# The first half's residual under the second half's output product, its sums of squares between the tiles, and x reloaded in halves

### Which function is being tuned?

```python
def _rms_norm(z, g):
    zf = z.astype(jnp.float32)
    zf = zf * lax.rsqrt(jnp.mean(zf * zf, axis=-1, keepdims=True) + RMS_EPS)
    return (zf * g.astype(jnp.float32)).astype(z.dtype)

def first_block(x, ...):
    h = x
    for l in range(DEPTH):
        mix = _token_mixer(_rms_norm(h, pre_mix_g[l]), ...)   # ends in: concat([y_a, y_b]) @ w_out
        h = h + _rms_norm(mix, post_mix_g[l])
        ffn = _channel_mixer(_rms_norm(h, pre_ffn_g[l]), w_up[l], ...)   # starts in: hn @ w_up
        h = h + _rms_norm(ffn, post_ffn_g[l])
    return h

def reference(x, ...):
    x = first_block(x, ...)
    return second_block(x, ...)
```

### Which lines change?

The sums of squares of the first half's output start behind its own fifth tile, not behind the second half's first (`SUMS_BEHIND`), and six of the eight of the second half run behind its tiles. VectorE runs six residual tiles of the first half among the second half's sums, not two (`EARLY`). The second norm's 16 sums all stand in the second half of the first up projection; before, the first half's stood in the first. ScalarE casts eight weight units there, not four, and in another order with the normalised values (`first_norms`). The second half of the stored output returns one weight unit earlier, and x returns in halves: tiles 5 to 7 early, 0 to 4 later. `square_index` gives the order of the squares in their four buffers.

```diff
@@ -110,7 +110,10 @@
 
 OUT_SUMS = (1, 2, 2, 2, 0)
 
-ROOT_AT = (2, 4)
+EARLY = (6, 5)
+
+SUMS_BEHIND = {(0, 4): [(0, 0)], (0, 5): [(0, 1)], (0, 6): [(0, 2)], (0, 7): [(0, 3)], (1, 0): [(0, 4), (0, 5)], (1, 1): [(0, 6), (0, 7)],
+               (1, 2): [(1, 0)], (1, 3): [(1, 1)], (1, 4): [(1, 2)], (1, 5): [(1, 3)], (1, 6): [(1, 4)], (1, 7): [(1, 5)]}
 GATES_EARLY = sum(c < GN_MEANS[0] for c in GATE_CHUNKS)
 GATE_STORED = GATES_EARLY - 4
 
@@ -138,7 +141,7 @@
 UNITS = U_IN2 + UNITS_IN2
 assert UNITS % 2 == 0
 
-OUT1_HIGHS = range(U_OUT1 + KT + 2, U_OUT1 + KT + 6)
+OUT1_HIGHS = range(U_OUT1 + KT + 2, U_FFN1 + 2)
 INVERSE_HIGHS = range(CONV1 + 6, UNITS_IN1 + 2)
 ACT_HIGHS = (0, 1) + tuple(INVERSE_HIGHS) + tuple(OUT1_HIGHS) + tuple(range(U_FFN1 + 2, U_IN2 + 2))
 
@@ -384,6 +387,10 @@
 
         half_sq, half_added, half_var, half_rs = sem("half_squared"), sem("half_added"), sem("half_var"), sem("half_rs")
         half_tile = [t[:, c] for t in (sq, sums) for c in (slice(0, HT), slice(HT, T))]
+
+        def square_index(q, b, m):
+
+            return 2 * KT + 2 * m + b if q == 1 else KT * (2 * q + b) + m
         setup_done = sem("setup_done")
 
         def steps(name, names, streams=1, offset=0):
@@ -638,10 +645,18 @@
                     swapped(bon[:, :, HT:], bon_scr, slice(0, NP), HALVES[1], bon_half_in)
                     swapped(gate[:, 0:GATE_STORED, HT:], gate_scr, slice(0, GATE_STORED), HALVES[1], gate_half_in)
                     sums_reload(0)
-                if k == KT + 4:
+                if k == KT + 3:
                     sums_reload(1)
+                    sp.wait_ge(*a_r.at(NCH - 1, "out", 1))
+                    sp.wait_ge(*d_r.at(NCH - 1, "s", 1))
+                    sp.wait_ge(*a_gt.at(2 * NP - 1, "ev"))
+                    for b in range(2):
+                        x_reload(range(5, KT), b)
+                if k == KT + 6:
+                    sp.wait_ge(*d_gl.at(2 * NP - 1, "lo"))
+                    x_reload(range(5), 0)
                 if k == KT + 7:
-                    x_reload()
+                    x_reload(range(5), 1)
 
             def sums_reload(b):
 
@@ -654,10 +669,11 @@
                     m = slice(KT // 2 * q, KT // 2 * q + KT // 2)
                     sp.dma_start(o1[:, m, HALVES[b]], o_scr[m, :, HALVES[b]].rearrange("m p t -> p m t")).then_inc(o_in[q], 16)
 
-            def x_reload():
-                sp.wait_ge(*d_gl.at(2 * NP - 1, "lo"))
-                for m in range(KT):
-                    sp.dma_start(h[:, m, :], x_in[m]).then_inc(x_ld[m], 16)
+            def x_reload(tiles, b):
+                for m in tiles:
+                    if b:
+                        sp.wait_ge(x_ld[m], 32)
+                    sp.dma_start(h[:, m, HALVES[b]], x_in[m][:, HALVES[b]]).then_inc(x_ld[m], 16)
 
             sp.dma_start(par[:], params).then_inc(par_in, 16)
             for m in range(KT):
@@ -1081,10 +1097,11 @@
 
             def half_sum(q, b, m):
 
-                pe.wait_ge(half_sq, KT * (2 * q + b) + m + 1)
+                i = square_index(q, b, m)
+                pe.wait_ge(half_sq, i + 1)
                 if m == 0:
                     pe.wait_ge(*(a_gl.at(2 * NP - 1, "ln"), (half_var, b + 1), d_f_last.at((0, KT + 2)[b], "add"), d_f_last.at(2 * KT - 1, "add"))[q])
-                mm(ps[1 + b][:, HT:] if q == 2 else ps[3][:, HALVES[b]], ptile("ones"), half_tile[m % 4], start=m == 0, stop=m == KT - 1).then_inc(half_added, 1)
+                mm(ps[1 + b][:, HT:] if q == 2 else ps[3][:, HALVES[b]], ptile("ones"), half_tile[i % 4], start=m == 0, stop=m == KT - 1).then_inc(half_added, 1)
 
             for b in range(2):
 
@@ -1100,11 +1117,8 @@
                             ins = mm(out1_bank(m), w[n % 2][:, NP * (m % 2) + k, :], x[:, k, HALVES[b]],
                                      start=k + j == 0, stop=k == NP - 1 and j == 2)
                     ins.then_inc(*((w_used, 1) if m % 2 else p_o1.inc("m")))
-                    if b and m < NP:
-                        for k in (2 * m, 2 * m + 1):
-                            half_sum(0, 0, k)
-            for m in range(KT):
-                half_sum(0, 1, m)
+                    for c, k in SUMS_BEHIND.get((b, m), ()):
+                        half_sum(0, c, k)
 
 
             def up1(p, n, s):
@@ -1130,27 +1144,30 @@
                                 ins = mm(ps[2 + m % 2][:, c], w[u % 2][:, 4 * t + g, :], x[:, b, c], start=t + q == 0, stop=t == 1 and q == 2)
                     ins.then_inc(w_used if g == 3 else dn1, 1)
 
-            def first_units(n0, q, xh, xl, st_lo):
+            def first_units():
 
                 for b in range(2):
                     for j in range(2):
-                        n = n0 + j
+                        n = U_FFN1 + j
                         pe.wait_ge(w_ready, n + 1)
-                        if j:
-                            pe.wait_ge(half_var, b + 1 + (q - 1) // 2 * 3)
-                        elif b == 0 and q == 1:
-                            pe.wait_ge(*d_o1.at(2 * KT - 1, "add"))
+                        pe.wait_ge(*d_o1.at(KT + 4 + 2 * b + j, "add"))
                         for k in range(KT):
                             if j == 0:
-                                pe.wait_ge(*st_lo.at(KT * b + k, "lo"))
-                            for i, (w, x) in enumerate(((w_hi, xh), (w_hi, xl), (w_lo, xh))):
+                                pe.wait_ge(*d_h1l.at(KT * b + k, "lo"))
+                            for i, (w, x) in enumerate(((w_hi, u2_hi), (w_hi, u2_lo), (w_lo, u2_hi))):
                                 ins = mm(ps[j][:, HALVES[b]], w[n % 2][:, k, :], x[:, k, HALVES[b]], start=k + i == 0, stop=k == KT - 1 and i == 2)
                             if b and k == KT - 1:
                                 ins.then_inc(w_used, 1)
-                            if j == 0:
-                                half_sum(q, b, k)
-
-            first_units(U_FFN1, 1, u2_hi, u2_lo, d_h1l)
+                            if (b, j) == (0, 0) and k < 2:
+                                half_sum(0, 1, KT - 2 + k)
+                            if (b, j) == (1, 0):
+                                if k:
+                                    half_sum(1, 1, k - 1)
+                                half_sum(1, 0, k)
+                            if (b, j, k) == (1, 1, 0):
+                                half_sum(1, 1, KT - 1)
+
+            first_units()
             for p in range(1, NF1):
                 n = U_FFN1 + up_unit(p)
                 up1(p, n, n % 2)
@@ -1819,7 +1836,7 @@
                     V.scalar_tensor_tensor(out=o1[:, m, c], in0=o1[:, m, c], scalar=pcol(out_gain, m), in1=rs[:, c],
                                            op0=ALU.mult, op1=ALU.mult).then_inc(*st.inc("scale"))
                     if q == 0:
-                        dve.wait_ge(x_ld[m], 32)
+                        dve.wait_ge(x_ld[m], 16 * (b + 2))
                     dve.wait_ge(*st.at(KT * b + m, "scale"))
                     V.tensor_tensor(h[:, m, c], h[:, m, c], o1[:, m, c], ALU.add).then_inc(*st.inc("res"))
 
@@ -1828,7 +1845,7 @@
                     dve.wait_ge(*a_st.at(KT * b + m, "hi"))
                     lo_of(lo[:, m, c], h[:, m, c], hi[:, m, c], pcol(gain, m)).then_inc(*st_lo.inc("lo"))
 
-                early = (2, 5)[q // 2]
+                early = EARLY[q // 2]
                 for m in range(KT):
                     if q:
                         added(1, m)
@@ -2504,17 +2521,9 @@
             for i in range(NP):
                 squares(1, i)
             factors(1, range(NP))
-            weight_high(OUT1_HIGHS[0])
-            normed_hi(1, 0)
-            normed_hi(1, 1)
-            weight_high(OUT1_HIGHS[1])
-            for i in (2, 3):
-                normed_hi(1, i)
-            for n in OUT1_HIGHS[2:]:
-                weight_high(n)
-
             def half_square(q, b, m):
-                i = KT * (2 * q + b) + m
+
+                i = square_index(q, b, m)
                 if i > 3:
                     act.wait_ge(half_added, i - 3)
                 if q % 2 == 0:
@@ -2530,33 +2539,49 @@
                 act.wait_ge(half_var, k + 1)
                 A(rs[:, c], rs[:, c], ACT.Exp, scale=-0.5).then_inc(half_rs, 1)
 
-            def half_norms(q, bank, st, a_st, hi, gain):
+            def first_norms():
 
                 def high(b, m):
-                    act.wait_ge(*st.at(KT * b + m, "res"))
-                    A(hi[:, m, HALVES[b]], h[:, m, HALVES[b]], ACT.Copy, scale=pcol(gain, m)).then_inc(*a_st.inc("hi"))
-
-                k = 3 * q // 2
-                for m in range(KT):
-                    half_square(q, 0, m)
-                for m in range(KT):
-                    half_square(q, 1, m)
-                    if m == ROOT_AT[q // 2]:
-                        half_root(k, bank[0], HALVES[0], st)
-                    if m >= KT - 3 and m < KT - 1:
-                        high(0, m - KT + 3)
-                for m in range(KT):
```

(47 more changed lines are left out.)

### Where does the old version spend its time?

The page is one execution under the profiler, slowest core; times in us unless marked ns, Lnnn a source line. Parts: engine busy times, 40 slices in busy tenths (PEclk is TensorE's granted clock), DMA queues, the critical chain, the costliest instruction groups (busy, mean ns, idle before and its releaser), DMA issues.

```text
span 1731.2 us, 24714 instructions; the slowest of 8 cores (1719.0 to 1731.2 us)
## 1 busy us (share of the span) xinstructions
PE 1678.3 (97%) x10684; PEld 1304.6 (75%) x10684; DVE 1043.0 (60%) x1114; ACT 520.7 (30%) x693; POOL 403.5 (23%) x162
## 2 busy tenths in 40 slices
PE   7999999998999999999999999999999999999997
PEld 5777788877776568888888888888886678666775
DVE  6566889633356687557557566566565842223787
ACT  5443311233344441111111111111113530043676
POOL 2444332222323412222222222222221064000000
PEclk9999999999999999999999999999999999999899
DMA  5122353544434401111111111111111011673992
GB/s 188 47 92 94 101 154 110 144 127 138 123 88 172 144 25 49 49 49 49 49 49 49 49 49 49 49 49 46 45 46 47 13 51 72 211 275 113 335 334 108
DMA packets 77084, 174.58 MB, mean 101 GB/s; under 512 B 26408, under 2 KB 32936, under 8 KB 76976
## 3 DMA queue, kind: packets, MB, share of 16 engines
q1 hardware_dynamic: 48496, 149.50, 26.8%
q10 hardware_dynamic: 28480, 23.50, 4.3%
HBM read 153.55 MB, written 19.40 MB: 100 GB/s over the span
## 4 chain that ended last, share of the span: by engine, by line
PE 89%; DVE 6%; issue 2%; ACT 2%; POOL 1%; DMA 0%; SPq 0%; DVEq 0%; ACTq 0%; POOLq 0%
PE ps L741 41%; PE ps L1130 13%; PE ps L1203 5%; PE ps L1415 4%; PE ps L1277 3%; PE ps L955 3%; PE ps L858 3%; PE ps L1087 2%; PE ps L1100 2%; PE ps L891 1%; PE ps L1291 1%; PE ps L798 1%; PE ps L1225 1%; DVE own_lo L1518 1%; PE ps L1330 1%
## 5 line engine op out<-in xcount | busy, mean ns | idle before, releaser
L714 POOL TENSOR_TENSOR w_lo<-w_raw,w_hi 128x1024 fp32r<-128x1024 f32 x117 | 293.9, 2512 | 703.0 <-ACT w_hi L2360 700.1
L741 PE MATMUL ps<-u_hi,w_hi 128*128 128x512 f32 x1072 | 336.6, 395 | 12.1 <-DVE w_lo L1518 9.7
L741 PE MATMUL ps<-u_lo,w_hi 128*128 128x512 f32 x1072 | 331.8, 391 | 0.0
L741 PE MATMUL ps<-u_hi,w_lo 128*128 128x512 f32 x1072 | 331.1, 390 | 0.0
L741 PEld LDWEIGHTS ps<-u_hi,w_hi 128*128 128x128 f32 x1072 | 200.9, 188 | 61.8 <-DVE w_lo L1518 10.1
L741 PEld LDWEIGHTS ps<-u_lo,w_hi 128*128 128x128 f32 x1072 | 202.3, 189 | 42.6
L741 PEld LDWEIGHTS ps<-u_hi,w_lo 128*128 128x128 f32 x1072 | 202.1, 188 | 42.5
L2360 ACT ACTIVATE w_hi<-w_raw 128x1024 fp32r<-128x1024 f32 x79 | 83.5, 1059 | 349.8 <-PE ps L741 238.6
L700 POOL TENSOR_TENSOR w_hi<-w_raw,cst 128x1024 fp32r<-128x1024 f32 x38 | 98.2, 2583 | 333.0 <-PE ps L741 141.7
L1887 DVE TENSOR_TENSOR o<-o,ps 128x1024 f32<-128x1024 f32 x72 | 87.5, 1216 | 44.2 <-PE ps L1130 43.7
L1130 PE MATMUL ps<-f_hi,w_hi 128*128 128x512 f32 x320 | 99.7, 393 | 0.2
(11 more groups left out here) (360 smaller groups left out, 2869.9 us busy)
## 6 DMA issues: line engine op xcount, KB each, us to landing
w_raw<-weights SPq DMA_DIRECT2D x120, 512.0 KB, 3.5
ring<-own_weights SPq DMA_DIRECT2D x114, 512.0 KB, 8.6
x<-xT SPq DMA_DIRECT2D x8, 512.0 KB, 12.0
o_scr<-o_st ACTq DMA_DIRECT2D x16, 256.0 KB, 4.3
o<-o_scr SPq DMA_DIRECT2D x4, 1024.0 KB, 8.3
h<-xT SPq DMA_DIRECT2D x8, 512.0 KB, 10.5
bon_scr<-q ACTq DMA_DIRECT2D x4, 512.0 KB, 2.7
kap_scr<-k_st ACTq DMA_DIRECT2D x4, 512.0 KB, 2.7
```

Of the source, the lines that this page charges most:

```text
L714: nc.gpsimd.tensor_tensor(lo[:], w_raw[s][:], hi[:].bitcast(F32), ALU.subtract).then_inc(w_ready, 1)
L741: ins = mm(acc[:, c], w[s][:, k, :], x[:, c], start=start and j == 0, stop=stop and j == 2)
```

### How fast was the old version?

| what | value |
|---|---|
| time, median of 3 runs (range) | 1725.63 us (1722.88 to 1813.72) |
| profiled execution, its own time | 1732.99 us |
| its span, slowest core (all cores) | 1731.2 us (1719.0 to 1731.2) |
| TensorE busy | 1678.3 us, 97% of the span |
| VectorE / ScalarE / GpSimd busy | 1043.0 / 520.7 / 403.5 us |
| share of the chain that ended last | TensorE 89%, VectorE 6%, ScalarE 2%, issue 2%, GpSimd 1% |
| 524.0 to 556.0 us (end of the scan, first half's output tiles) | TensorE busy 28.80 of 32.00 us, VectorE 24.44 |
| 556.1 to 581.5 us (second half's output tiles) | TensorE busy 25.40 of 25.40 us at a granted clock of 0.93, VectorE 3.48, DMA share 0.71 |
| 581.4 to 635.4 us (rest of them, residual, first up projections) | TensorE busy 49.27 of 54.00 us, VectorE 46.38 |

### What did the forecast say?

TensorE was taken to set the pace from 524 to 635 us, stopped at a few places. Gains and losses summed to 9.2 - 0.7 - 2.5 = 6.0 us, so 1725.6 - 6.0 = 1719.6 us, range 1712 to 1727.

### Faster or slower?

Change in run time: -0.39%.

The changed kernel takes 1717.97 us (median of 6 runs) beside 1724.32 us for the kernel before (6 runs on the same chip): 6.35 us less. The ratio is 0.9961 with a 95% interval of 0.9947 to 0.9974, which is 4.5 to 9.1 us less. Two of the six executions before and one of the six after are slow ones, some 80 us and more above the others; the rest have medians of 1722.95 and 1717.92 us, 5.0 us apart, and the ratio is taken from them alone. The changed kernel is faster by more than the measurement's uncertainty, and within 2%.

What follows compares the result with a forecast made beforehand.

Steps and rivals of the forecast that it cites:

- The pause of 3.29 us before the second half's tiles goes: Output product: TensorE's 3.29 us wait for a weight unit's low part goes, as the unit is cast two tiles earlier.
- The slowed products behind that pause, 1.9 us, go too: Second half's tiles: products at 0.63 us, otherwise 0.39, cost 1.9 us, which goes if the pause lowered the clock.
- All of the gain reaches the end: After 635 us TensorE is busy without pause, so the whole 6.0 us comes off the kernel's time.
- The wait of 2.02 us for a square goes: Before the output's last two sums: 2.02 us goes, as six of the second half's eight sums move between its tiles.
- the 2.0 us that the first up projection's tiles lose by waiting for VectorE's low values: First up projections' input tiles: residuals ready earlier end most of 2.0 us of paced tiles, with waits of 0.30 us.
- One tile of TensorE's work moves ahead of the last sum and root of the norm, 0.7 us back: Tail from last root to full up projections: its 7.25 us stays, one tile moves ahead of it, 0.7 us lost.
- VectorE, held up three times by GpSimd's splits, is late by 2.5 us at the last sum: Between the tiles: additions of 0.69 us take 2.70 during GpSimd's splits; three such blocks cost an estimated 2.5 us.
- a slack of 4.7 us: VectorE's spare time, some 4.7 us, in the stretch where three additions were expected to be blocked by GpSimd's splits.
- 9.2 us taken away, as forecast in sum: From 524 to 635 us: the 3.29, 1.9 and 2.02 us and most of the 2.0 us go, together 9.2 us.

### Why the prediction came close, and which of its steps failed

The prediction was 1719.6 us, 6.0 us less than before; measured were 1717.97 us, 6.35 us less. The main cause is as it said: TensorE sets the pace, and the change fills or ends its pauses while TensorE's work stays as it is. On every core the stretch from the first output product to the first full up projection went from 104.93 to 97.81 us (medians of 8 cores). The gain needs VectorE's residual under the second half's sums: with everything changed but four of the six early residual tiles put back, the stretch took 108.00 us and the kernel 1.0022 times its old time. What the sums between the tiles are worth by themselves isn't measured, as no run has them back in their old places with all else changed; two runs bear on it, in the first point below.

Point by point:

- **The pause of 3.29 us before the second half's tiles goes.** It went, but this step failed: the prediction named the earlier cast of the weight unit as the cause, and the cast wasn't needed. With it put back late in the changed kernel the stretch is 97.80 us, as with it early, and the pause stays away. What fills the pause then is the four sums of squares behind the first half's last tiles, 3.4 us of TensorE work that stood among the second half's first tiles before. The cast moved by itself in the kernel before takes 3.84 us off the stretch and leaves a wait of 0.83 us for a low value there: the change has two cures for one pause, and their gains don't add up.
- **The slowed products behind that pause, 1.9 us, go too.** They went: the granted clock from 556 to 581 us rose from 0.93 to 1.00. The size was 1.54 us, from the one core of the kernel before that kept its clock there (103.39 us beside 104.93).
- **All of the gain reaches the end.** This step failed too, as the clock also falls behind the tail's pause, which the prediction put at nothing. There it fell on 2 of 8 cores before and on 6 of 8 after, each time for 1.6 us, so that the median gain shrinks from 7.12 us at the first full up projection to 5.55 us at the first down projection. Averaged over the cores the shrinking is 0.8 us, from 7.0 to 6.3 us. With the next weight unit cast ahead of the last root, the pause at the tail and all falls behind it were gone, and the way to the first down projection took 139.04 us in place of 143.02.
- **The wait of 2.02 us for a square goes, and so do the 2.0 us that the first up projection's tiles lose by waiting for VectorE's low values.** Right: neither is in the trace after, and both were still there in the kernel before with only the cast moved. The starts of TensorE's rows in the kernel before put the loss at those tiles at 1.83 us.
- **One tile of TensorE's work moves ahead of the last sum and root of the norm, 0.7 us back.** Right: the pause at the tail grew from 1.83 to 2.47 us, and with that sum alone put back the stretch took 97.12 us, 0.69 us less.
- **VectorE, held up three times by GpSimd's splits, is late by 2.5 us at the last sum.** The mechanism was right; the size and the place were not. The loss was 1.2 us, at the seventh tile of the first up projection. Three such blocks stand in the trace, but only one reached TensorE. With the split of that one weight unit cut to an eighth (its low values are then old ones) the stretch took 96.58 us, 1.23 us less. It came just as the last two low values of the first half were due; what the earlier ones cost was made up before TensorE needed the values. The 2.5 us don't follow from the prediction's own terms either: three blocks of 2.0 us less a slack of 4.7 us give 1.3 us.

A pause costs TensorE more than the idle time in its row shows. The rows of the kernel before around the first two pauses, core 4:

```profile
552.41 0.39 PE L1100 MATMUL ps<-m_hi,w_lo 128*128 128x512 f32 x1
...
556.43 0.40 PE L1100 MATMUL ps<-m_lo,w_hi 128*128 128x512 f32 x1
```

```profile
591.78 1.02 PE L1087 MATMUL ps<-sums,cst 128*128 128x512 f32 x2
...
595.38 0.80 PE L1147 MATMUL ps<-u_hi,w_hi 128*128 128x512 f32 x1
```

The first two starts are 4.02 us apart; two products follow each other in 0.46 us elsewhere, so the pause of 3.29 us costs 3.56. The other two are 3.60 us apart, and 1.32 us where nothing waits, so the pause of 2.02 us costs 2.28. The measured terms for the stretch are then 3.56 + 1.54 + 2.28 + 1.83 = 9.2 us taken away, as forecast in sum, and 0.69 + 1.23 = 1.9 us given back, 7.3 us in all beside 7.12 us measured. The forecast of the whole time was closer than its steps: it gave too much to VectorE's lateness (1.3 us) and nothing to the clock's fall at the tail (1.6 us in the median, 0.8 us in the mean). The two errors work against each other, and that is luck. The whole time can't tell the steps apart, as its interval is 4.5 to 9.1 us.

That VectorE waits for GpSimd is seen in the changed kernel, too: an addition of two tiles of 128x512 takes 2.72 us beside a split of 2.41 us, and 0.69 us otherwise. VectorE's timeline and GpSimd's, on core 0:

```profile
572.23 2.72 DVE L1841 TENSOR_TENSOR h<-h,o 128x512 f32<-128x512 f32 x1
...
576.97 0.69 DVE L1841 TENSOR_TENSOR h<-h,o 128x512 f32<-128x512 f32 x1
```

```profile
571.99 2.41 POOL L730 TENSOR_TENSOR w_lo<-w_raw,w_hi 128x1024 fp32r<-128x1024 f32 x1 [5.71 <-ACT w_hi L2377]
```

The addition begins 0.24 us after the split and ends 0.55 us after it. The Trainium skill, page "SBUF — State Buffer", section "Who interferes with whom", says that a VectorE instruction with two inputs in SBUF contends with a GpSimd instruction that reads SBUF; it calls the shared ports an exclusive lock and says that the order of issue decides who is blocked. The trace agrees: the split was first, and the addition ended behind it.

### What carries over to other kernels?

Before pricing the end of a pause, ask which other part of the change also fills it: two cures for one pause don't add up, and one run with either left out tells. Work for TensorE that is ready early (here sums of squares) is worth most where TensorE waits. Look, too, at the engine that makes the values for the next stage: here, with VectorE's residual not let run under that work, the stretch grew by 3.07 us over the old kernel's in place of shrinking by 7.12. When a pause with a fall of the clock is removed, look at the next pause behind it, and carry the sum past that one.

### What did the runs show of the hardware?

The granted clock fell to half behind short pauses between dense products, and not always. Behind a tail pause of 1.80 to 1.83 us it fell on 2, 5 and 3 of 8 cores in three kernels, behind one of 2.47 us on 6, 7 and 5 of 8 in three others. With the residual late it fell on 2 of 8 behind the same 2.47 us; there all cores had already been at half clock some 30 us before. It fell on none where the pause was gone. Each fall cost 1.6 us (45.2 us in place of 43.6 us for the same 192 products). Why one core fell and another didn't with the same instructions and pauses is open: the runs show only that without the pause there was no fall, and they are one execution of each kernel on 8 cores. A window of the changed kernel's core 3 around its tail, granted clock 0.72, and one of core 3 with the next weight unit cast ahead of the last root, 1.00:

```profile
623.00:629.00 6.00, 5.54 (x17) 4.44 (x18) 5.86 (x6) 2.01 (x2) 0.60 (x2) 0.72 0.28 87
```

```profile
628.00:634.00 6.00, 5.95 (x26) 4.61 (x25) 5.86 (x6) 1.84 (x2) 0.00 (x0) 1.00 0.00 0
```

The Trainium skill, page "TensorE: Matmul & The Clock Gate", section "Part 1: The HAM clock gate", has two levels for this clock, 1.2 and 2.4 GHz, set by how busy the array has lately been. The rows of this stretch agree: a product has 0.63 us at a granted clock of 0.50 and 0.39 us at 1.00, with starts 0.43 and 0.23 us apart.
